# Router of a two-layer decoder step: logits as rows during the output product, choice and slots ahead of the softmax

## Chip, core and metric

One core of one Trainium2 chip. The time is the device time of one execution in microseconds, of a kernel that computes a whole inference step for 256 prompt tokens and 64 sample tokens (8 sequences of 8), in float32.

## What is computed

Two layers. Each normalises the tokens, runs a mixer (layer 0: retention and block-sparse attention, layer 1: a state-space scan), multiplies by an output matrix, adds to the residual, normalises again and runs a mixture of experts. The part that matters here, for a token row `t` after the second normalisation (the row times `1/rms`, times a gain per column):

```
lg = t @ w_rg                          # 4 groups
pg = softmax(lg); gi = argmax(lg); wg = pg[gi]
le = (t @ w_re).reshape(4, 4)[gi]      # the 4 experts of that group
top_p, top_i = top_k(softmax(le), 2)
gate = wg * top_p / sum(top_p)
h = silu(t @ w_g[e]) * (t @ w_u[e])    # 1024 x 512, for the two experts e
out = sum over e of gate[e] * (h @ w_d[e])
```

## The kernel before

The tokens lie turned: `hT` (residual) and `xnT` (normalised) have the 1024 model columns on partitions, as 8 pieces of 128, and the 320 tokens along the row. All five engines run programs of their own, written out by hand in the order in which they execute, and meet by semaphores; nothing reorders them.

`even_out_pe` (line 1127) and `odd_out_pe` (line 2367) are the output products. Each of 8 pieces `c` is summed in a PSUM bank; VectorE adds it to `hT` (lines 1145 and 2406), ScalarE squares the new `hT` piece (line 253), and TensorE multiplies the squares by ones into bank 7 (`norm_part_pe`, line 263), one piece behind the product. In layer 0 a piece is 12 matmuls in a row; in layer 1 two rounds of four pieces go over four weight slots, and the first four ones matmuls stand inside the second round. A float32 matmul runs as two passes, so the trace holds two records for each.

Then the path is one chain. ScalarE takes the root (line 255), VectorE the reciprocal (line 270) and the 8 pieces of `xnT` (line 273). `route_pe` (line 1183) multiplies `xnT` as stationary operand by the 20 router columns, for three token tiles and 8 pieces (line 1189). It also turns `xnT` back into token rows, six pieces through banks 3 and 4 (line 1197), which `route_act` copies to `xn_tok` (line 1220). VectorE (`route_dve`, line 1236) copies the logits (line 1262), does the softmax over groups and over experts with two exponentials on ScalarE (line 1216), and marks the first of equal maxima with `first_hot`, up to the one-hot `chosen` (lines 1284, 1286). TensorE counts the places of the chosen tokens with a triangle of ones (line 1203); VectorE makes slot numbers `slot_i` of it (lines 1296 to 1309).

`moe_pool` waits for the slots and for the token rows and scatters each row to its two slots in DRAM (line 1643, six indirect DMAs of up to 128 rows). ScalarE reads the rows of an expert back (line 1511), TensorE turns them (line 1439) and runs gate and up products (line 1453) and down products (line 1473). An expert has at most 64 slots in layer 0 and 96 in layer 1; the count is read back as `route_i`, and another path is there for more.

Weights of an expert are three loads of 2 MB on SP's queue, into six ring slots, two experts deep. Once the output product is done, SP loads expert 1 in layer 0 (expert 0 was loaded before) and experts 0 and 1 in layer 1. The loads for expert 2 and those after it wait in `experts_sp` (line 1712):

```
sp.wait_ge(sem("gu_ready"), 4 * e - 4 + UP * l)    # line 1717
expert_piece(sp, l, e, par, 0)
expert_piece(sp, l, e, par, 1)
sp.wait_ge(sem("down_done"), 8 * e - 8 + DN * l)
expert_piece(sp, l, e, par, 2)
```

## Time and profile before

| | us |
|---|---|
| runs, median (lowest to highest) | 1675.9 (1669.13 to 1676.91) |
| the profiled execution | 1667.68 |
| its span | 1666.0 |
| TensorE busy | 1411.2 (85%) |
| VectorE busy | 619.8 (37%) |
| ScalarE busy | 366.7 (22%) |
| POOL busy | 111.7 (7%) |

PE is TensorE's matmul row and PEld its weight loads; DVE is VectorE, ACT ScalarE, POOL GpSimd, SP the sync engine; a q behind an engine's name marks a DMA issue. A line of a view in order of time gives the start, the length, the engine, the line of the program, what is written from what, and how often; in brackets stands how long the engine sat idle before it and what ended that. In the tables of stretches the clock is the share of 2.4 GHz that TensorE was granted (0.50 is 1.2 GHz), and the DMA share is that of the 16 DMA engines. Busy shares are averages over the program; what a change in one stage is worth is read from that stage.

### The profile page before, as it was taken

Reading aid. Unit: us, or ns where it says so; the run is one execution under the profiler, and the core shown is the slowest. Engines: PE = TensorE matmul, PEld = TensorE weight load, DVE = VectorE, ACT = ScalarE, POOL = GpSimd, SP = SyncE. Lnnn points to the kernel's source line nnn. Section 1 sums busy time; section 2 is a strip of 40 time slices with the busy share of each in tenths; the row PEclk is TensorE's granted clock in tenths of the full one; section 3 lists DMA queues with packets and bytes.
Section 4 is the critical chain, followed back from the end, with each engine's and each line's share of the span. In section 5 each row is a group of like instructions: output and inputs, shape, how many; then the busy total and the mean of one; then the engine's idle time right before and its main releaser. Section 6 shows DMA issues by size and latency. Waiting matters only on the chain. (4 is left out here: it accounts for less than half of the span.)

```text
span 1666.0 us, 33341 instructions
## 1 busy us (share of the span) xinstructions
PE 1411.2 (85%) x13819; PEld 943.8 (57%) x13819; DVE 619.8 (37%) x1466; ACT 366.7 (22%) x954; POOL 111.7 (7%) x187
## 2 busy tenths in 40 slices
PE   5999878788889587777748999999889769999995
PEld 3434545456556455544536766666567546676674
DVE  3225167766511310100125778877810401111112
ACT  1011244544421100000003333443310110100011
POOL 0001102322210100000020000000000000000001
PEclk9999968777879588898978999999889779999997
DMA  9367348987861589999992445555240769999983
GB/s 315 136 248 252 126 133 272 313 291 247 315 240 37 190 296 396 397 386 397 392 283 66 112 146 161 162 169 180 100 138 1 293 220 394 396 384 388 383 321 115
DMA packets 198631, 407.74 MB, mean 245 GB/s; under 512 B 14632, under 2 KB 101401, under 8 KB 198425
## 3 DMA queue, kind: packets, MB, share of 16 engines
q1 hardware_dynamic: 163760, 333.21, 55.2%
q0 software_dynamic: 14880, 48.98, 8.8%
q10 hardware_dynamic: 19836, 23.36, 4.7%
q8 instruction: 113, 1.85, 0.5%
q14 instruction: 42, 0.34, 0.1%
HBM read 363.86 MB, written 41.64 MB: 243 GB/s over the span
## 5 line engine op out<-in xcount | busy, mean ns | idle before, releaser
L1453 PE MATMUL four<-ring,arena 128*32 128x256 f32 x4096 | 260.7, 410 | 67.3 <-issue 65.7
L1453 PEld LDWEIGHTS four<-ring,arena 128*32 128x32 f32 x4096 | 167.2, 118 | 152.1 <-issue 100.3
L1984 PE MATMUL four<-xnT,ring 128*128 128x320 f32 x768 | 215.9, 435 | 0.0
L1984 PEld LDWEIGHTS four<-xnT,ring 128*128 128x128 f32 x768 | 142.5, 190 | 62.0 <-issue 8.0
L1473 PE MATMUL bank<-ring,arena 128*32 128x256 f32 x2560 | 144.8, 380 | 5.1 <-issue 2.7
L1576 DVE TENSOR_TENSOR arena<-arena,four 128x128 f32<-128x128 f32 x64 | 18.5, 289 | 319.5 <-ACT arena L1519 319.5
L1473 PEld LDWEIGHTS bank<-ring,arena 128*32 128x32 f32 x2560 | 96.5, 110 | 43.4 <-issue 9.6
L1519 ACT ACTIVATE arena<-four 128x128 f32<-128x128 f32 x64 | 17.8, 278 | 333.6 <-PE four L1453 333.6
L766 DVE STREAM_TRANSPOSE ring<-ring 128x1024 f32<-128x1024 f32 x64 | 76.3, 1225 | 39.3 <-PE four L866 16.1
L808 POOL DMA_DIRECT2D ring<-in_cache_v x128 | 69.1, 540 | 223.0 <-issue 210.3
L343 PE MATMUL four<-ring,xnT 128*128 128x512 f32 x160 | 72.8, 611 | 0.0
L2383 PE MATMUL four<-ring 128*128 128x320 f32 x256 | 69.6, 432 | 0.0
L1586 DVE COPY arena<-bank 128x256 f32<-128x256 f32 x40 | 17.0, 425 | 119.0 <-PE bank L1473 119.0
L2383 PEld LDWEIGHTS four<-ring 128*128 128x128 f32 x256 | 48.6, 190 | 20.1
L1453 PE MATMUL bank<-ring,arena 128*32 128x256 f32 x1024 | 58.7, 379 | 0.0
L1135 PE MATMUL four<-catT,ring 128*128 128x320 f32 x192 | 55.6, 449 | 0.5 <-DVE catT L1084 0.5
L1439 PE MATMUL four<-ident,arena 64*128 64x64 f32 (+1 forms) x256 | 25.7, 244 | 32.7 <-DMA arena<-x_slots 32.7
L343 PEld LDWEIGHTS four<-ring,xnT 128*128 128x128 f32 x160 | 30.7, 195 | 39.5 <-issue 39.2
L1453 PEld LDWEIGHTS bank<-ring,arena 128*32 128x32 f32 x1024 | 40.8, 110 | 14.5
L2277 DVE SCALAR_TENSOR_TENSOR arena<-arena,cos 128x256 f32<-128x256 f32 x96 | 46.5, 485 | 3.4
L1135 PEld LDWEIGHTS four<-catT,ring 128*128 128x128 f32 x192 | 37.9, 198 | 17.0 <-issue 2.0
L1643 POOL DMA_INDIRECT x_slots<-arena,slot_i x12 | 11.5, 955 | 534.7 <-DVE slot_i L1309 531.6
(406 smaller groups left out, 1923.3 us busy)
## 6 DMA issues: line engine op xcount, KB each, us to landing
ring<-in_w_expert_down SPq DMA_DIRECT2D x32, 2048.0 KB, 12.8
ring<-in_w_expert_gate SPq DMA_DIRECT2D x32, 2048.0 KB, 13.6
ring<-in_w_expert_up SPq DMA_DIRECT2D x32, 2048.0 KB, 19.2
ring<-in_cache_k SPq DMA_DIRECT2D x128, 256.0 KB, 4.5
ring<-in_cache_v POOLq DMA_DIRECT2D x128, 256.0 KB, 5.8
ring<-in_w_in_even SPq DMA_DIRECT2D x9, 2048.0 KB, 15.9
ring<-in_w_in_odd SPq DMA_DIRECT2D x16, 1024.0 KB, 9.5
ring<-in_w_in_odd SPq DMA_DIRECT2D x16, 512.0 KB, 10.6
```

Source lines behind the costliest of these rows:

```text
L343: mm = pe.matmul(b[:, :], xnT[:, k, P * t:P * t + P], slot_k[n % N_SLOTS][:, k, :], start=(k == 0), stop=(k == KC - 1))
L766: dve.transpose(kT[:, 1024 * u:1024 * u + 1024], k_unit[u % 4]).then_inc(sem("kt_turned"), 1)
L808: eng.dma_start(dst[:, k, :], d[cache][0][bass.ds(page, 1)].rearrange("a s h e -> s (a h e)"))\
L1135: mm = pe.matmul(bank[c % 4][:, 0:NT], slot_f[W_OUT_SLOTS[k // 4]][:, k % 4, P * c:P * c + P], catT[:, k, :], start=(k == 0), stop=(k == 11))
L1439: mm = pe.transpose(bank[half][:, cap * c:cap * c + cap], x_rows[0:cap, par, P * (4 * half + c):P * (4 * half + c) + P], ident[0:cap, 0:cap])
L1453: mm = pe.matmul(bank[2 + s][pair_rows(p), 0:256].rearrange("p (q n) -> p q n", q=2), x_in[par][:, k, 32 * s:32 * s + 32], w[:, :, k, P * ...
L1473: mm = pe.matmul(bank[6 + n % 2][pair_rows(c), 0:256], hid_t[:, s, 32 * f:32 * f + 32], slot_f[3 * par + 2][:, f, 256 * c:256 * c + 256], ...
L1519: act.activation(sil_s[:, s, :], bank[2 + s][:, 0:P], ACT.Silu).then_inc(sem("sil_done"), 1)
L1576: dve.tensor_tensor(hid_s[e % 2][:, s, :], sil_s[:, s, :], bank[2 + s][:, P:2 * P], ALU.mult).then_inc(sem("hid_done"), 1)
L1984: mm = pe.matmul(bank[c % 3][:, 0:NT], w[:, k, P * (c % 4):P * (c % 4) + P], xnT[:, k, 0:NT], start=(k == 0), stop=(k == KC - 1))
L2277: own(dve.scalar_tensor_tensor(out=acc_p, in0=r[:, k:k + SEQ], scalar=w, in1=acc_p, op0=ALU.mult, op1=ALU.add))
L2383: mm = pe.matmul(bank[c % 4][:, 0:NT], slot_f[s][:, k, P * c:P * c + P], y_cat[:, 4 * s + k, :], start=(s == 0 and k == 0), stop=(s == 1 a ...
```

## The change

`gained` scales each new piece of `hT` by the gain alone, so `xnT` lacks the factor `1/rms`. `route_part_pe` adds one router matmul per piece behind the ones matmul, with the 20 router columns as stationary operand: the raw logits arise as 20 rows in bank 6 during the output product. Row 32 of `route_rows` takes the sum of squares. Three transposes bring logits and sums to token rows. The choice is made on raw logits (a positive factor per token changes no maximum), with `hot_of` in place of `first_hot`. `1/rms` is made for three columns and applied by ScalarE to the turned token rows. Counting takes 4 matmuls, not 9. Slots come ahead of the softmax, which follows with the factor on the shifted logits. `first_hot`, the 24 matmuls of line 1189 and the calls of `norm_act` and `norm_dve` ahead of both routers are gone; `odd_out_pe` and `odd_out_dve` call `route_part_pe` and `gained` as layer 0's functions do. The experts' code and SP's program are as before.

```diff
+        def gained(dve, own, l, c):
+
+            own.settle()
+            own.step_to(dve.tensor_scalar(xnT[:, c, 0:NT], hT[:, c, :], g_ffn[:, l, c:c + 1], None, ALU.mult),
+                        sem("xn_ready"), XN_BEFORE[1 + 2 * l] + c + 1)
+
+        def route_rows_act(act, own, l):
+
+            k = 1 + 2 * l
+            own(act.activation(part(16592, 1), eps[:, :], ACT.Sqrt))
+            for i, (c, cols, n) in enumerate(NORM_PARTS[k]):
+                act.wait_ge(sem("h_ready"), H_BEFORE[k] + i + 1)
+                own.step_to(act.activation(sq[:, c, cols], hT[:, c, cols], ACT.Square), sem("norm_sq"), SQ_BEFORE[k] + i + 1)
+            act.wait_ge(sem("norm_sum"), k)
+            own.step_to(act.copy(route_rows[32:33, 0:NT], bank[7][32:33, 0:NT]), sem("norm_root"), k + 1)
+
+        def route_setup_dve(dve, own):
+            own(dve.memset(route_rows, 0.0))
+            own(dve.memset(chosen_4[:, 3, :], 0.0))
+            for i in range(4):
+                own(dve.memset(order[:, :, i:i + 1], float(8 >> i)))
+
+        def route_part_pe(pe, l, c):
+            norm_part_pe(pe, 1 + 2 * l, c)
+            if c == 0:
+                pe.wait_ge(sem("wr_loaded"), 64)
+            pe.wait_ge(sem("xn_ready"), XN_BEFORE[1 + 2 * l] + c + 1)
+            mm = pe.matmul(bank[6][0:20, 0:NT], wr[:, l, c, :], xnT[:, c, 0:NT], start=(c == 0), stop=(c == KC - 1))
+            if c == KC - 1:
+                mm.then_inc(sem("routed"), 1)
...
-                    norm_part_pe(pe, 1, c - 1)
-            norm_part_pe(pe, 1, KC - 1)
+                    route_part_pe(pe, 0, c - 1)
+            route_part_pe(pe, 0, KC - 1)
 
         def even_out_dve(dve, own):
+            route_setup_dve(dve, own)
             for c in range(KC):
                 dve.wait_ge(sem("even_out"), c + 1)
                 own.step_to(dve.tensor_tensor(hT[:, c, :], hT[:, c, :], bank[c % 4][:, 0:NT], ALU.add), sem("h_ready"), KC + c + 1)
+                gained(dve, own, 0, c)
...
         def route_pe(pe, l):
-            pe.wait_ge(sem("wr_loaded"), 64)
-            for t in range(3):
-                for k in range(KC):
-                    if t == 0:
-                        pe.wait_ge(sem("xn_ready"), XN_BEFORE[1 + 2 * l] + k + 1)
-                    mm = pe.matmul(bank[0][:, 20 * t:20 * t + 20], xnT[:, k, P * t:P * t + P], wr[:, l, k, :],
-                                   start=(k == 0), stop=(k == KC - 1))
-            mm.then_inc(sem("routed"), 1)
-
-            for i, (t, half) in enumerate((t, half) for t in range(3) for half in range(2)):
+            def piece(i):
+                t, half = i // 2, i % 2
                 n = P if t < 2 else NS
                 to_bank(pe, l, i)
                 for c in range(4):
                     mm = pe.transpose(moved_in(i)[0:n, P * c:P * c + P], xnT[:, 4 * half + c, P * t:P * t + n], ident[:, :])
                 mm.then_inc(sem("moved"), 1)
 
-            pe.wait_ge(sem("route_step"), 5 * l + 3)
-            for t in range(4):
-                for u in range(min(t + 1, 3)):
-                    mm = pe.matmul(bank[1][:, 16 * t:16 * t + 16], earlier[:, :] if u == t else ones[:, :], chosen[:, u, :],
-                                   start=(u == 0), stop=(u == min(t, 2)))
+            pe.wait_ge(sem("norm_root"), 2 + 2 * l)
+            pe.wait_ge(sem("route_step"), route_step(l, ROWS))
+            for t in range(3):
+                mm = pe.transpose(bank[0][:, 33 * t:33 * t + 33], route_rows[:, P * t:P * t + P], ident[0:33, 0:33])
             mm.then_inc(sem("routed"), 1)
+            for i in range(4):
+                piece(i)
+            pe.wait_ge(sem("route_step"), route_step(l, CHOSEN))
+            pe.matmul(bank[1][:, 0:64], earlier[:, :], chosen_4.rearrange("p t e -> p (t e)"), start=True, stop=False)
+            for u in range(3):
+                mm = pe.matmul(bank[1][:, 16 * u + 16:64].rearrange("p (t e) -> p t e", e=16), ones[:, :],
+                               chosen[:, u, :].unsqueeze(1).to_broadcast([P, 3 - u, 16]), start=False, stop=(u == 2))
+            mm.then_inc(sem("routed"), 1)
+            for i in range(4, 6):
+                piece(i)
...
+            act.wait_ge(sem("route_step"), route_step(l, TOKENS))
+            own.step_to(act.activation(rs_tok, logit[:, :, 32:33], ACT.Sqrt, bias=eps[:, :], scale=1.0 / D_MODEL),
+                       sem("route_exp"), 3 * l + 1)
+            act.wait_ge(sem("route_step"), route_step(l, SCALES))
             for i in range(6):
                 t, n = i // 2, (P if i < 4 else NS)
                 act.wait_ge(sem("moved"), MOVES * l + i + 1)
-                own.step_to(act.copy(xn_tok[0:n, t, 512 * (i % 2):512 * (i % 2) + 512].rearrange("p (b i q) -> p b i q", b=2, i=2),
-                                     moved_in(i)[0:n, :].rearrange("p (b q i) -> p b i q", b=2, i=2)),
+                own.step_to(act.activation(xn_tok[0:n, t, 512 * (i % 2):512 * (i % 2) + 512].rearrange("p (b i q) -> p b i q", b=2, i=2),
+                                           moved_in(i)[0:n, :].rearrange("p (b q i) -> p b i q", b=2, i=2), ACT.Identity,
+                                           scale=rs_tok[0:n, t, :]),
...
+            def hot_of(eq, x, m):
                 step(dve.tensor_reduce(m, x, AX_X, ALU.max))
+                step(dve.tensor_tensor(eq, x, wide(m), ALU.is_equal))
+                step(dve.tensor_tensor(eq, eq, order, ALU.mult))
+                step(dve.tensor_reduce(rem, eq, AX_X, ALU.max))
+                step(dve.tensor_tensor(eq, eq, wide(rem), ALU.is_equal))
...
+            dve.wait_ge(sem("routed"), 3 * l + 1)
+            own.step_to(dve.tensor_copy(route_rows[0:20, 0:NT], bank[6][0:20, 0:NT]), sem("route_step"), route_step(l, ROWS))
+            dve.wait_ge(sem("routed"), 3 * l + 2)
+            own.step_to(dve.tensor_copy(logit, bank[0][:, 0:99].rearrange("p (t n) -> p t n", t=3)),
+                        sem("route_step"), route_step(l, TOKENS))
+            own.settle()
+            lg, le = logit[:, :, 0:4], by_group(logit[:, :, 4:20])
+            hot_of(rb, lg, mg)
+            dve.wait_ge(sem("route_exp"), 3 * l + 1)
+            own.step_to(dve.reciprocal(rs_tok, rs_tok), sem("route_step"), route_step(l, SCALES))
+            step(dve.tensor_tensor(by_group(r16), le, rb.unsqueeze(3).to_broadcast([P, 3, 4, 4]), ALU.mult))
             step(dve.tensor_reduce(rc, r16.rearrange("p t (g e) -> p t e g", g=4), AX_X, ALU.add))
+            hot_of(rd, rc, v)
+            step(dve.scalar_tensor_tensor(out=re_, in0=rd, scalar=-3.0e38, in1=rc, op0=ALU.mult, op1=ALU.add))
+            hot_of(rf, re_, v2)
             step(dve.tensor_tensor(rd, rd, rf, ALU.add))
+            step(dve.tensor_tensor(by_group(chosen), rb.unsqueeze(3).to_broadcast([P, 3, 4, 4]),
                                    rd.unsqueeze(2).to_broadcast([P, 3, 4, 4]), ALU.mult))
+            own.step_to(dve.memset(chosen[NS:P, 2, :], 0.0), sem("route_step"), route_step(l, CHOSEN))
+            own.settle()
+            dve.wait_ge(sem("routed"), 3 * l + 3)
+            step(dve.tensor_tensor(place, bank[1][:, 0:48].rearrange("p (t e) -> p t e", t=3),
+                                   number[:, 16 * l:16 * l + 16].unsqueeze(1).to_broadcast([P, 3, 16]), ALU.add))
+            step(dve.tensor_tensor(place, place, chosen, ALU.mult))
+            own(dve.tensor_reduce(hi, place, AX_X, ALU.max))
+            step(dve.tensor_reduce(lo, place, AX_X, ALU.add))
+            own(dve.tensor_tensor(lo, lo, hi, ALU.subtract))
+            own(dve.tensor_scalar(slot_i[:, 0, :].unsqueeze(2), hi, -1.0, None, ALU.add))
+            own.settle()
+            own.step_to(dve.tensor_scalar(slot_i[:, 1, :].unsqueeze(2), lo, -1.0, None, ALU.add), sem("route_step"), route_step(l, SLOTS))
...
+            for i, (e, x, m) in enumerate(((ra, lg, mg), (re_, rc, v))):
+                step(dve.tensor_tensor(e, x, wide(m), ALU.subtract))
+                own.step_to(dve.tensor_tensor(e, e, wide(rs_tok), ALU.mult), sem("route_step"), route_step(l, EXPS + i))
```

**Order on TensorE, behind the last group of the output product in layer 0.** `wr` holds the router columns, `xnT` the pieces. Before:

```order
L1135 MATMUL four<-catT,ring 128x320 x11
L263 MATMUL bank<-arena,ones 128x320 [waits norm_sq] x2
L1189 MATMUL four<-wr,xnT 128x20 [waits xn_ready,wr_loaded]
L1189 MATMUL four<-wr,xnT 128x20 [waits xn_ready] x7
L1189 MATMUL four<-wr,xnT 128x20 x16
L1197 MATMUL four<-ident,xnT 128x128 x4
```

Now, with the group ahead of the last one:

```order
L294 MATMUL bank<-arena,ones 128x320 [waits norm_sq]
L285 MATMUL bank<-xnT,wr 20x320 [waits xn_ready]
L1166 MATMUL four<-catT,ring 128x320 [waits h_ready]
L1166 MATMUL four<-catT,ring 128x320 x11
L294 MATMUL bank<-arena,ones 128x320 [waits norm_sq]
L285 MATMUL bank<-xnT,wr 20x320 [waits xn_ready]
L294 MATMUL bank<-arena,ones 128x320 [waits norm_sq]
L285 MATMUL bank<-xnT,wr 20x320 [waits xn_ready]
L1237 MATMUL four<-ident,arena 128x33 [waits route_step,norm_root]
```

The 24 router matmuls behind the product became eight, one behind each ones matmul, and three narrow transposes stand behind them.

**Order on TensorE, around the counting, in layer 0.** `earlier` is the triangle that counts. Before:

```order
L1197 MATMUL four<-ident,xnT 64x128 [waits moved_taken]
L1197 MATMUL four<-ident,xnT 64x128 x3
L1197 MATMUL bank<-ident,xnT 64x128 [waits moved_taken]
L1197 MATMUL bank<-ident,xnT 64x128 x3
L1203 MATMUL four<-arena,earlier 128x16 [waits route_step]
L1203 MATMUL four<-arena,ones 128x16
```

Now:

```order
L1231 MATMUL bank<-ident,xnT 128x128 x3
L1242 MATMUL four<-arena,earlier 128x64 [waits route_step]
L1244 MATMUL four<-arena,ones 128x48
L1244 MATMUL four<-arena,ones 128x32
L1244 MATMUL four<-arena,ones 128x16
L1231 MATMUL four<-ident,xnT 64x128 [waits moved_taken]
L1231 MATMUL four<-ident,xnT 64x128 x3
L1231 MATMUL bank<-ident,xnT 64x128 [waits moved_taken]
```

The last two pieces moved behind the counting.

## Rows read from the trace of the kernel before

**Rows 1.** VectorE in order of time: start us, us, line, tiles, count [idle before <-releaser]
```profile
535.84 0.49 DVE L1145 TENSOR_TENSOR hT<-hT,four 128x320 f32<-128x320 f32 x1 [6.51 <-PE four L1135]
...
551.80 0.22 DVE L1262 COPY arena<-four 128x60 f32<-128x60 f32 x1 [7.53 <-PE four L1189]
...
560.23 0.07 DVE L1286 MEMSET arena<- 64x16 f32 x1
...
564.49 0.17 DVE L1296 COPY arena<-four 128x16 f32<-128x16 f32 x1 [2.85 <-PE four L1203]
...
566.23 0.16 DVE L1309 CAST slot_i<-arena 128x3 int32<-128x3 f32 x1
...
1301.41 0.49 DVE L2406 TENSOR_TENSOR hT<-hT,four 128x320 f32<-128x320 f32 x1 [2.21 <-PE four L2383]
...
1328.72 0.17 DVE L1296 COPY arena<-four 128x16 f32<-128x16 f32 x1 [1.01 <-PE four L1203]
```

**Rows 2.** POOL in order of time, the scatter of layer 0 and of layer 1
```profile
566.67 1.04 POOL L1643 DMA_INDIRECT x_slots<-arena,slot_i  x1 [95.07 <-DVE slot_i L1309]
...
573.04 0.89 POOL L1643 DMA_INDIRECT x_slots<-arena,slot_i  x1 [0.30 <-issue]
...
1330.90 1.02 POOL L1643 DMA_INDIRECT x_slots<-arena,slot_i  x1 [436.54 <-DVE slot_i L1309]
```

**Rows 3.** PE in order of time, router and start of the experts, both layers
```profile
529.18 6.62 PE L1135 MATMUL four<-catT,ring 128*128 128x320 f32 x24
535.64 0.70 PE L263 MATMUL bank<-arena,ones 128*128 128x320 f32 x2
536.88 0.81 PE L263 MATMUL bank<-arena,ones 128*128 128x320 f32 x2 [0.54 <-ACT arena L253]
541.17 10.59 PE L1189 MATMUL four<-wr,xnT 128*128 128x20 f32 x48 [3.48 <-DVE xnT L273]
...
558.79 1.06 PE L1197 MATMUL bank<-ident,xnT 128*64 128x128 f32 x4
560.36 0.61 PE L1203 MATMUL four<-arena,earlier 128*128 128x16 f32 x2 [0.50 <-DVE arena L1286]
...
580.71 1.09 PE L1439 MATMUL four<-ident,arena 64*128 64x64 f32 x8 [16.33 <-DMA arena<-x_slots]
...
1326.43 0.40 PE L1203 MATMUL four<-arena,earlier 128*128 128x16 f32 x2 [0.50 <-DVE arena L1286]
...
1344.93 1.51 PE L1439 MATMUL four<-ident,arena 96*128 96x96 f32 x8 [16.32 <-DMA arena<-x_slots]
```

**Rows 4.** stretches: length, busy us of PE, PEld, DVE, ACT, POOL; clock; DMA; GB/s
```profile
500.00:536.00 36.00, 36.00 (x136) 25.30 (x134) 2.60 (x6) 2.35 (x5) 0.00 (x0) 1.00 0.00 0
560.00:565.00 5.00, 4.02 (x18) 3.92 (x18) 1.76 (x11) 0.47 (x1) 0.00 (x0) 0.50 0.00 0
620.00:700.00 80.00, 59.82 (x892) 39.03 (x887) 7.33 (x21) 5.48 (x17) 0.00 (x0) 0.88 1.03 392
1326.00:1330.00 4.00, 2.18 (x18) 2.09 (x18) 2.42 (x16) 0.54 (x1) 0.00 (x0) 0.93 1.02 409
1385.00:1500.00 115.00, 108.00 (x1899) 78.05 (x1894) 15.60 (x40) 11.60 (x34) 0.00 (x0) 1.00 1.03 390
```

**Rows 5.** SP's issues in order of time, around both routers
```profile
592.22 0.38 SPq L1709 DMA_DIRECT2D ring<-in_w_expert_gate  x1
...
1301.40 0.38 SPq L1709 DMA_DIRECT2D ring<-in_w_expert_gate  x1
...
1360.57 0.38 SPq L1709 DMA_DIRECT2D ring<-in_w_expert_gate  x1
```

**Rows 6.** ACT in order of time, the last piece of turned rows, layer 0
```profile
559.89 0.58 ACT L1220 COPY arena<-bank 64x512 f32<-64x512 f32 x1 [0.27 <-PE bank L1197]
```

**Rows 7.** landing of line 1511's reads, from 1335 to 1345 us
```profile
DMA to landing us min/median/max: 3.3/3.7/4.1
```

**Rows 8.** landing of line 1511's reads, from 1370 to 1600 us
```profile
DMA to landing us min/median/max: 6.9/7.9/8.2
```

More of the change, by code:

```diff
@@ L1154, in build @@
         gu = part(8320, 2, NT)
-        logit = part(16200, 3, 20)
+        logit = part(16200, 3, 33)
+        order = part(16552, 3, 4)
+        route_rows = part(8000, NTP)[0:33, :]
+        ROUTE_STEPS = 9
+        ROWS, TOKENS, SCALES, CHOSEN, SLOTS, FULL, EXPS, GATES = 1, 2, 3, 4, 5, 6, 7, 9
         ra, rb, rc, rd, re_, rf = (part(16300 + 12 * i, 3, 4) for i in range(6))
@@ L1159, in build @@
         r1 = [part(16520 + 3 * i, 3, 1) for i in range(10)]
+        rs_tok = r1[9]
         gate_T = part(16600, NT)
-        chosen, place = part(16920, 3, 16), part(16970, 3, 16)
-        counts = part(17020, 16)
+        chosen_4, place = part(16920, 4, 16), part(16986, 3, 16)
+        chosen = chosen_4[:, 0:3, :]
+        counts = part(17036, 16)
         xn_tok = part(0, 3, D_MODEL)
@@ L1241, in route_dve @@
             wide = lambda x, n=4: x.to_broadcast([P, 3, n])
-            def first_hot(eq, rem):
-                step(dve.tensor_scalar(rem, eq[:, :, 0:1], -1.0, 1.0, ALU.mult, ALU.add))
-                for i in range(1, 4):
-                    step(dve.tensor_tensor(eq[:, :, i:i + 1], eq[:, :, i:i + 1], rem, ALU.mult))
-                    if i < 3:
-                        step(dve.tensor_tensor(rem, rem, eq[:, :, i:i + 1], ALU.subtract))
-            def shifted_exp(x, m, i):
-                step(dve.tensor_reduce(m, x, AX_X, ALU.max))
-                own.step_to(dve.tensor_tensor(ra, x, wide(m), ALU.subtract), sem("route_step"), 5 * l + i + 1)
@@ L1256, in exp_sum_of @@
[L1256 to L1258 removed]
+            by_group = lambda x: x.rearrange("p t (g e) -> p t g e", g=4)
+            def hot_of(eq, x, m):
+                step(dve.tensor_reduce(m, x, AX_X, ALU.max))
+                step(dve.tensor_tensor(eq, x, wide(m), ALU.is_equal))
+                step(dve.tensor_tensor(eq, eq, order, ALU.mult))
+                step(dve.tensor_reduce(rem, eq, AX_X, ALU.max))
+                step(dve.tensor_tensor(eq, eq, wide(rem), ALU.is_equal))
@@ L1259, in exp_sum_of @@
+            def exp_sum_of(x, m, i):
+                dve.wait_ge(sem("route_exp"), 3 * l + 2 + i)
+                step(dve.tensor_reduce(m, x, AX_X, ALU.add))
                 step(dve.reciprocal(m, m))
-            dve.wait_ge(sem("routed"), 2 * l + 1)
-            step(dve.tensor_copy(logit, bank[0][:, 0:60].rearrange("p (t n) -> p t n", t=3)))
-            lg, le = logit[:, :, 0:4], logit[:, :, 4:20].rearrange("p t (g e) -> p t g e", g=4)
             mg, wg, rem, m2, v, v2, ts = r1[:7]
-            step(dve.tensor_reduce(mg, lg, AX_X, ALU.max))
@@ L1275, in route_dve @@
-            step(dve.tensor_tensor(rc, ra, wide(m2), ALU.mult))
-            step(dve.tensor_reduce(v, rc, AX_X, ALU.max))
-            step(dve.tensor_tensor(rd, rc, wide(v), ALU.is_equal))
-            first_hot(rd, rem)
-            step(dve.scalar_tensor_tensor(out=re_, in0=rd, scalar=-2.0, in1=rc, op0=ALU.mult, op1=ALU.add))
-            step(dve.tensor_reduce(v2, re_, AX_X, ALU.max))
-            step(dve.tensor_tensor(rf, re_, wide(v2), ALU.is_equal))
-            first_hot(rf, rem)
+            hi, lo = r1[7:9]
@@ new lines, in route_dve @@
+            own(dve.tensor_scalar(slot_i[:, 0, :].unsqueeze(2), hi, -1.0, None, ALU.add))
+            own.settle()
+            own.step_to(dve.tensor_scalar(slot_i[:, 1, :].unsqueeze(2), lo, -1.0, None, ALU.add), sem("route_step"), route_step(l, SLOTS))
+            step(dve.tensor_copy(counts, bank[1][:, 48:64]))
+            step(dve.tensor_reduce(most[:, 0:1], counts, AX_X, ALU.max))
+            own.step_to(dve.tensor_copy(route_i[:, 0:1], most[0:1, 0:1]), sem("route_step"), route_step(l, FULL))
@@ L1287, in route_dve @@
+            for i, (e, x, m) in enumerate(((ra, lg, mg), (re_, rc, v))):
+                step(dve.tensor_tensor(e, x, wide(m), ALU.subtract))
+                own.step_to(dve.tensor_tensor(e, e, wide(rs_tok), ALU.mult), sem("route_step"), route_step(l, EXPS + i))
+            exp_sum_of(ra, wg, 0)
+            exp_sum_of(re_, m2, 1)
+            step(dve.tensor_tensor(rc, re_, wide(m2), ALU.mult))
             step(dve.tensor_tensor(rc, rc, rd, ALU.mult))
@@ L1291, in route_dve @@
             step(dve.tensor_tensor(rc, rc, wide(ts), ALU.mult))
[L1292 to L1309 removed]
+            own.step_to(dve.tensor_tensor(by_group(gate_tok), rb.unsqueeze(3).to_broadcast([P, 3, 4, 4]),
+                                          rc.unsqueeze(2).to_broadcast([P, 3, 4, 4]), ALU.mult), sem("route_step"), route_step(l, GATES))
             own.settle()
```

59 lines of the change are left out of this document (16 added, 43 removed).

## The prediction

> **What bounds the kernel now.** I read the page for the shares, then each engine in order of time around the two routers, then the stretches' clock and DMA share, then landings of single transfers. Times below are the trace's; T0 is the start of the residual add behind the last output-product group: 535.84 us in layer 0, 1301.41 us in layer 1 [rows 1]. From T0 to the first scatter of token rows on POOL are 30.83 us in layer 0 (566.67) and 29.49 us in layer 1 (1330.90) [rows 1, 2]. In that time one engine hands to the next: TensorE's router matmuls alone take 10.59 us, VectorE then goes from the logit copy at 551.80 to the choice's last memset at 560.23 in 39 small steps (0.216 us each), TensorE counts places until VectorE takes over at 564.49, and the last slot is written at 566.39 [rows 1, 3]. The scatter and the first read of expert rows cost another 14.04 us in layer 0 and 14.03 us in layer 1 until TensorE starts on the experts (580.71, 1344.93) [rows 2, 3]. So T0 to the experts is 44.87 us and 43.52 us.
>
> This counts in full. Through the experts the DMA engines are busy all the time (share 1.03 at 392 and 390 GB/s) while TensorE has gaps in layer 0 (59.82 of 80 us) [rows 4]. The weight stream restarts only when expert 0's gate and up products are done: SP issues the next load at 592.22, 11.5 us after the experts' start, and at 1360.57 in layer 1, 15.6 us after it [rows 3, 5]. Whatever brings the experts' start forward brings the restart, and so the end of the stream, forward by the same time.
>
> **Added inside the output product.** Each of the eight 128-row pieces gets a matmul of 20 stationary columns and 320 moving ones, two passes of float32. A pass of 320 columns takes 0.269 us (24 passes from 529.18 to 535.64) [rows 3], so 0.54 us each. TensorE has no gap there (36.00 of 36.00 us, clock 1.00, that is 2.4 GHz) [rows 4], so seven of the eight lengthen the product: +3.8 us per layer. VectorE's scaling by the gain (at most the add's 0.49 us, which is as wide and has one operand more) [rows 1] stands behind the add and ahead of the next add, which is a group of matmuls away: 24 passes, 6.5 us, in layer 0; 8 passes, 2.2 us, in layer 1. So TensorE does not wait for it. If that cover were gone, each group would wait up to 0.9 us. The six memsets ahead of the product lie in the idle time before the first group.
>
> **From T0 to the scatter, anew.** The last ones matmul still starts at T0+1.04 and ends at T0+1.85 (536.88, 0.81 us) [rows 3]. With the eighth router matmul: 2.39. ScalarE copies the row of squares beside it. VectorE copies 20 rows of 320 columns out of PSUM; priced as the add of that width, 0.49 us [rows 1]: 2.95 with the hand-overs. Three transposes of 33 columns, bounded by the counting matmuls (18 passes in 4.13 us in layer 0, 2.29 us in layer 1, by the starts 560.36 to 564.49 and 1326.43 to 1328.72) [rows 1, 3], cost 0.4 to 0.7 us; the copy of 99 logits 0.22 us: 3.8. From there to CHOSEN VectorE has 22 steps where 39 stood: 22 x 0.216 = 4.75, so T0+8.55. The square root of three columns on ScalarE hides beside the first five steps; were it late, it would hold only the reciprocal and what follows. The counting is now 8 passes: 1.0 to 1.8 us by the same two rows, T0+9.6 to 10.4. Two branches follow. VectorE: 7 steps at 0.17 (11 steps from 564.49 to 566.39), slots at 10.8 to 11.6. TensorE: the last two pieces of the turned rows, now queued behind the counting. In layer 0 the last piece starts at 558.79 and ScalarE has it at 560.47, 1.68 us; the one ahead of it adds at most the 1.06 us of its four transposes [rows 3, 6]; at full clock perhaps 1.7 for both. That gives 11.1 to 12.9: the pieces, not the slots, are last. With 0.28 us for POOL to start (566.39 to 566.67), the first scatter stands at T0+11.4 to 13.2. I take 12.5: TensorE is mostly idle there, and the counting ran at 1.2 GHz in layer 0 (granted 0.50) and near 2.4 in layer 1 (0.93) [rows 4]. ScalarE's copies now multiply by a column; I price them as the copy, 0.58 us. Behind the new wait for the scales stand only these copies on ScalarE, and behind the wait for CHOSEN on TensorE only the counting and the last two pieces. SP's queue is untouched; POOL waits for the same two things as before.
>
> The softmax's remaining steps go behind the slots: 18 on VectorE, two exponentials on ScalarE with a table load, then the six steps that were there. At 0.216 us these are 5.2 us, beside the 14 us in which rows are scattered and read. Nobody waits for the gates before the outputs are weighed.
>
> **What becomes late next: the scatter meets the weights.** At T0 SP queues 6.3 MB in layer 0 and 12.6 MB in layer 1 (six loads from 1301.40 on) [rows 5]. At 409 GB/s [rows 4] that is 15.4 and 30.8 us. Before, the scatter began about when this was over; its 2.6 MB (2 x 320 rows of 4 KB) met free engines. At T0+12.5 it meets some 3 to 4 us of weights in layer 0, and the whole of the scatter lies under them in layer 1.
>
> No row here shows a scatter under a full weight queue. The bounds are nothing, and a scatter that lands only behind all the weights. The nearest row is the read of expert rows by ScalarE's queue: median 3.7 us to land when alone in layer 1, 7.9 us inside the weight stream [rows 7, 8]. I take an even share: 2.6 MB at 205 GB/s is 12.8 us where the free scatter took about 8 (six issues, 566.67 to 573.93), +4.8; and the first read lands 4.2 us later. So +9.0 us in layer 1, and +0.5 us in layer 0, where the scatter catches up once the weights are through.
>
> The Trainium skill says in "DMA: Bandwidth & Descriptors", section "Issuing engines are not separate DMA queues", that transfers started by different engines run on the same 16 DMA engines and interleave. It speaks against this change: by it the sum is the 18 us below; by the scatter rows alone, which are of free engines, it would be 28. The read of expert rows agrees with it (3.7 against 7.9 us).
>
> **The sum.** Layer 0: before 44.87; now 3.8 + 12.5 + 14.04 + 0.5 = 30.8; gain 14.0. Layer 1: before 43.52; now 3.8 + 12.5 + 14.03 + 9.0 = 39.3; gain 4.2. Together 18.2 us. The profiled execution took 1667.68 us and would become 1649.5. It lies 8 us under the median of the runs, 1675.9; the mean of the four known executions is 1672.4. I set the forecast on that mean: 1654 us.
>
> **Rivals.**
> - *No crowding.* POOL's rows are served at once and the first read too. For it: the scatter started beside the last weights in layer 1 and still took as long as in layer 0 (14.03 against 14.04 us). Against: the two landings. Gains 14.5 and 13.2: 1645 us. Chance 0.25.
> - *The scatter waits for all queued weights.* In layer 1 it moves from about T0+32, takes 6.4 us, and with landing and a free read (some 5 us) the experts start at T0+43.3; with 3.8 us that is 3.6 us lost. Layer 0 loses 1.1 of its gain. Gain 9.8: 1663 us. Chance 0.14.
> - *POOL cannot write its descriptors beside VectorE.* Now 24 steps of about 0.17 us stand beside the scatter; if each held POOL, 4.1 us per layer are lost: 1662 us. Against it: the first issue, with VectorE active, took 1.04 us, the last, with VectorE idle, 0.89 [rows 2]. Chance 0.04. The Trainium skill has this in "SBUF — State Buffer", section "SBUF: two separate sides": some VectorE operations lock a port that GpSimd needs to write descriptors. The trace shows at most 0.15 us of it.
> - *The change does not do what it says.* The new path has five hand-overs between engines that were not there; at 1 us each instead of 0.05 it gives back 5 us per layer. The gain is 8: 1664 us. Chance 0.05.
> - *Slower: the weight stream sets the pace by itself.* If the restart did not follow the experts' start but the end of the loads queued at T0, bringing the start forward gives nothing, and the seven matmuls per layer remain: +7.6, 1680 us. It decides once those loads end after expert 0's products. In layer 1 they end at about T0+40 with the scatter's and the reads' share, and the products at T0+35.5+15.6 = 51. Some 11 us would have to go. Chance 0.04.
>
> **How the numbers follow.** The forecast has 0.48. About 0.5% (8.4 us) is what a measurement of this kernel can tell from no change. No crowding at the short chain (11.4) and at the profiled execution's level would be 1637; waiting for all weights on the median's level 1666. I leave the outer part of the first and the slower case out: 1641 to 1667. Forecast, no crowding and most of the three small gains count as faster: 0.88; their rest is the same: 0.08; slower 0.04.
>
> **What would show it.** Right: 16 passes of a 20-column matmul on bank 6 in each output product; product groups 0.54 us further apart; the first scatter 11.4 to 13.2 us behind the last add; TensorE's wait for expert rows near 14 us in layer 0 and over 20 in layer 1; landings of the scatter in layer 1 well over 4.8 us. Wrong: the same 14 us in both layers (then 1645); scatter issues on POOL of 1.5 us or more; gaps between product groups; an expert stage that does not shift with its start; a last slot later than T0+13.

## The result: 0.5% faster, half of what was forecast

| | before | after |
|---|---|---|
| median of 20 runs each (lowest to highest), us | 1673.25 (1661.03 to 1677.1) | 1664.3 (1654.9 to 1670.18) |
| ratio, with its 95% interval | | 0.9946 [0.9929, 0.9963] |
| the profiled execution, and its span, us | 1667.68, 1666.0 | 1656.64, 1654.5 |
| TensorE, VectorE, ScalarE, POOL busy, us | 1411.2, 619.8, 366.7, 111.7 | 1397.8, 612.2, 368.3, 111.2 |

The time fell by 9 us where 18.2 were forecast. It lies in the range; the sign is right, the size is not. Runs of one kernel spread over 15 us, so marks inside the traces, counted from T0 (the start of the last residual add), say more than single times.

### The profile page after: what moved, and what is told of

It is laid out like the page before. It is cut to its first block and busy times, and to the rows that moved or that the text cites. A ratio compares the mean times of both kernels' runs of the same rounds, so it can differ in the third digit from the quotient of the medians.

```text
span 1654.5 us, 33201 instructions
## 1 busy us (share of the span) xinstructions
PE 1397.8 (84%) x13741; PEld 917.3 (55%) x13741; DVE 612.2 (37%) x1458; ACT 368.3 (22%) x956; POOL 111.2 (7%) x187
## 5 line engine op out<-in xcount | busy, mean ns | idle before, releaser
L1498 PE MATMUL four<-ring,arena 128*32 128x256 f32 x4096 | 259.4, 409 | 70.3 <-issue 68.7
L1498 PEld LDWEIGHTS four<-ring,arena 128*32 128x32 f32 x4096 | 165.0, 118 | 156.3 <-issue 105.1
L1484 PE MATMUL four<-ident,arena 64*128 64x64 f32 (+1 forms) x256 | 25.7, 244 | 44.4 <-DMA arena<-x_slots 44.4
L1498 PE MATMUL bank<-ring,arena 128*32 128x256 f32 x1024 | 58.6, 379 | 0.0
L1484 PEld LDWEIGHTS four<-ident,arena 64*128 64x128 f32 (+1 forms) x256 | 21.9, 145 | 48.4 <-issue 48.4
L1498 PEld LDWEIGHTS bank<-ring,arena 128*32 128x32 f32 x1024 | 39.9, 110 | 15.4
## 6 DMA issues: line engine op xcount, KB each, us to landing
ring<-in_w_in_odd SPq DMA_DIRECT2D x16, 512.0 KB, 10.8
```

What stands on the lines that cost most here:

```text
L1484: mm = pe.transpose(bank[half][:, cap * c:cap * c + cap], x_rows[0:cap, par, P * (4 * half + c):P * (4 * half + c) + P], ident[0:cap, 0:cap])
L1498: mm = pe.matmul(bank[2 + s][pair_rows(p), 0:256].rearrange("p (q n) -> p q n", q=2), x_in[par][:, k, 32 * s:32 * s + 32], w[:, :, k, P * ...
```

## The profile after

VectorE in order of time (start us, us, engine, line, operation, tiles, count, idle before and releaser): the last residual add of layer 0, the copy of the 20 raw logit rows, the last slots; then the last add of layer 1. They answer to [rows 1].

```profile
536.07 0.49 DVE L1177 TENSOR_TENSOR hT<-hT,four 128x320 f32<-128x320 f32 x1 [6.87 <-PE four L1166]
...
538.73 0.48 DVE L1308 COPY arena<-bank 20x320 f32<-20x320 f32 x1 [1.70 <-PE bank L285]
...
547.67 0.17 DVE L1337 TENSOR_SCALAR slot_i<-arena 128x3 int32<-128x3 f32 x1
...
1293.19 0.49 DVE L2452 TENSOR_TENSOR hT<-hT,four 128x320 f32<-128x320 f32 x1 [2.57 <-PE four L2428]
```

ScalarE's last scaled piece and the scatter on POOL, the latter answering to [rows 2]:

```profile
548.19 0.68 ACT L1264 ACTIVATE arena<-bank,arena 64x512 f32<-64x512 f32 x1 [0.17 <-PE bank L1231]
```

```profile
549.71 1.03 POOL L1688 DMA_INDIRECT x_slots<-arena,slot_i  x1 [79.41 <-DVE arena L1344]
...
556.06 0.89 POOL L1688 DMA_INDIRECT x_slots<-arena,slot_i  x1 [0.30 <-issue]
...
1306.79 1.02 POOL L1688 DMA_INDIRECT x_slots<-arena,slot_i  x1 [425.86 <-DVE arena L1344]
```

The chain did what was meant. From T0 to the first scatter are 13.64 us in layer 0 and 13.60 in layer 1, where 30.83 and 29.49 stood. The slots are there at 547.84 and the last scaled piece at 548.87: the pieces are last, as the prediction had it.

PE in order of time: one group of the output product with its ones and router matmuls, then the start of the experts in both layers (L1484, as in [rows 3]) with expert 0's first strip (L1498: the gate and up products of 32 of its rows, 64 passes).

```profile
489.45 0.72 PE L285 MATMUL bank<-xnT,wr 128*20 128x320 f32 x2
490.09 6.73 PE L1166 MATMUL four<-catT,ring 128*128 128x320 f32 x24
496.66 0.70 PE L294 MATMUL bank<-arena,ones 128*128 128x320 f32 x2
497.29 0.72 PE L285 MATMUL bank<-xnT,wr 128*20 128x320 f32 x2
497.93 6.73 PE L1166 MATMUL four<-catT,ring 128*128 128x320 f32 x24
504.50 0.70 PE L294 MATMUL bank<-arena,ones 128*128 128x320 f32 x2
...
565.61 1.08 PE L1484 MATMUL four<-ident,arena 64*128 64x64 f32 x8 [17.45 <-DMA arena<-x_slots]
567.37 6.18 PE L1498 MATMUL four<-ring,arena 128*32 128x256 f32 x64 [0.68 <-DVE arena L1617]
...
1332.24 1.51 PE L1484 MATMUL four<-ident,arena 96*128 96x96 f32 x8 [26.96 <-DMA arena<-x_slots]
1334.67 6.52 PE L1498 MATMUL four<-ring,arena 128*32 128x256 f32 x64 [0.92 <-DVE arena L1617]
```

The same strip in the kernel before, first in layer 0, then in layer 1:

```profile
582.48 5.26 PE L1453 MATMUL four<-ring,arena 128*32 128x256 f32 x64 [0.68 <-DVE arena L1572]
...
1347.36 5.11 PE L1453 MATMUL four<-ring,arena 128*32 128x256 f32 x64 [0.92 <-DVE arena L1572]
```

SP's first loads behind expert 0's products, both layers (as in [rows 5]), then four stretches, the first over the counting and the last turned pieces in layer 0 (length, busy us of PE, PEld, DVE, ACT, POOL; granted clock; DMA share; GB/s):

```profile
578.03 0.38 SPq L1754 DMA_DIRECT2D ring<-in_w_expert_gate  x1
...
1349.29 0.38 SPq L1754 DMA_DIRECT2D ring<-in_w_expert_gate  x1
```

```profile
545.07:548.07 3.00, 3.00 (x15) 2.41 (x14) 1.27 (x9) 0.68 (x1) 0.00 (x0) 0.50 1.02 408
565.00:573.00 8.00, 6.72 (x68) 4.01 (x72) 0.42 (x1) 1.66 (x2) 0.00 (x0) 0.53 0.15 42
1306.00:1330.00 24.00, 0.00 (x0) 0.00 (x0) 3.32 (x18) 1.60 (x3) 5.71 (x6) 0.50 1.02 408
1334.00:1341.00 7.00, 6.33 (x64) 3.31 (x64) 0.42 (x1) 1.28 (x1) 0.00 (x0) 0.53 0.37 116
```

Landing of layer 1's scatter in the kernel before (line 1643) and now (line 1688), and of the first two reads of its rows (line 1556, which answers to [rows 7]):

```profile
L1643 POOL DMA_INDIRECT x_slots<-arena,slot_i x6: 897/955/1023, 1330.9 to 1337.2; - x6
...
DMA to landing us min/median/max: 4.2/4.4/4.8
```

```profile
L1688 POOL DMA_INDIRECT x_slots<-arena,slot_i x6: 893/954/1020, 1306.8 to 1313.1; - x6
...
DMA to landing us min/median/max: 7.9/10.0/12.2
```

```profile
L1556 ACTq DMA_DIRECT2D arena<-x_slots x2: 339/390/442, 1325.4 to 1325.7; - x2
...
DMA to landing us min/median/max: 6.8/7.9/9.0
```

Each term of the sum can now be read, in us:

| | forecast, layer 0 / 1 | before | after |
|---|---|---|---|
| added ahead of T0 by the product | 3.8 / 3.8 | 0 | 5.05 / 5.05 |
| T0 to the first scatter | 12.5 / 12.5 | 30.83 / 29.49 | 13.64 / 13.60 |
| first scatter to the experts | 14.54 / 23.03 | 14.04 / 14.03 | 15.90 / 25.45 |
| experts to the restart of the weights | 11.51 / 15.64 | 11.51 / 15.64 | 12.42 / 17.05 |
| sum | 42.35 / 54.97 | 56.38 / 59.16 | 47.01 / 61.15 |

Layer 0 gains 9.4 us and layer 1 loses 2.0: 7.4 together, inside what the interval of the ratio allows (6.2 to 11.9 us). From the restart in layer 1 to the end of the span the two traces take the same (305.4 and 305.2 us), so what happens ahead of that restart counts in full. The profiled pair differs by 11.0 us (11.5 in the spans). The rest is not the change's as far as the traces show: in layer 0 the product starts 2.2 us earlier, and its first two groups, ahead of every added matmul, take 13.19 us where 15.84 stood at a granted clock of 0.83 (they take 14.50 in `wide_router` and 15.29 in `router_behind`); 0.9 us are lost between the layers.

## The experiments

My theory had four parts: the scatter and the reads of layer 1 lie under the six weight loads; the router matmuls cost more than their own passes; TensorE comes cold to the first strip; the chain is a little long. Each edit is on the changed kernel. Ratios are to the kernel before. The change by itself has 0.9946 [0.9929, 0.9963]: where a run's interval reaches into that one, what the edit gains over the change rests on the marks and not on the time.

**Crowding in layer 1.** `hold_l1` lets expert 1's loads wait for the scatter:

```diff
             for e in range(2):
+                if e == 1:
+                    sp.wait_ge(sem("rows_moved"), 144 + 96)
                 for q in range(3):
```

> Layer 1 alone: the three loads for expert 1 wait until the scatter has landed, so that only expert 0's 6.3 MB stand in SP's queue when the scatter starts, as in layer 0. Theory (the scatter and the first read lose bandwidth to the queued weights): the time from the first scatter to the experts' start in layer 1 falls from 25.45 us to about 16 (layer 0 of the changed kernel has 15.90 with 6.3 MB queued), the experts start some 9 us earlier, and the kernel takes about 9 us less than the changed one, ratio to before about 0.989. Rival 1 (the scatter is slow because POOL's descriptors or the DRAM writes are slow in this place, whatever SP has queued): 25 us stay, and the time does not move. Rival 2 (the held loads come too late for expert 1): the scatter falls to 16 us, but TensorE waits as long before expert 1's gate products, and the ratio stays near 0.9946.

Ratio 0.9892 [0.9849, 0.9935]. Its scatter lands like this, and its first turned row and restart stand here (PE, then SP):

```profile
L1688 POOL DMA_INDIRECT x_slots<-arena,slot_i x6: 894/957/1022, 1310.2 to 1316.5; - x6
...
DMA to landing us min/median/max: 4.7/4.9/5.5
```

```profile
1327.13 1.51 PE L1484 MATMUL four<-ident,arena 96*128 96x96 f32 x8 [18.48 <-DMA arena<-x_slots]
```

```profile
1343.29 0.38 SPq L1754 DMA_DIRECT2D ring<-in_w_expert_gate  x1
```

The landing goes back from 10.0 to 4.9 us, scatter to experts from 25.45 to 16.97, and the restart comes 46.73 us after T0 (1296.56) instead of 56.10. That is 9.4 us by marks and 9 by the ratios (whose intervals just touch): crowding of the scatter by the queued loads in layer 1 is shown. Whether they meet at the 16 DMA engines or in memory, no run separates.

This trace shows one thing more. In layer 0, where nothing was edited, the first scatter stands at T0+12.10 instead of 13.64, for the counting and the last pieces ran at a higher clock than in the changed kernel's trace (0.50 there):

```profile
547.57:550.57 3.00, 1.71 (x13) 1.31 (x13) 1.98 (x12) 1.73 (x3) 0.00 (x0) 1.00 1.02 418
550.57:553.57 3.00, 1.42 (x13) 1.15 (x12) 1.85 (x14) 1.97 (x3) 0.00 (x0) 0.73 1.02 407
```

**The router matmuls.** `wide_router` gives them 128 stationary columns, of which 108 are computed and never read; `router_behind` puts all eight behind the product. First the edit of `wide_router`, without the lines that lengthen and clear the memory behind `wr`:

```diff
...
-            mm = pe.matmul(bank[6][0:20, 0:NT], wr[:, l, c, :], xnT[:, c, 0:NT], start=(c == 0), stop=(c == KC - 1))
+            at = 160 * l + 20 * c
+            mm = pe.matmul(bank[6][:, 0:NT], wr_flat[:, at:at + P], xnT[:, c, 0:NT], start=(c == 0), stop=(c == KC - 1))
```

> The router matmul in the output product takes 128 stationary columns (the 20 and what lies behind them in memory; the rows behind the 20 are not read) instead of 20. Theory (a stationary operand of 20 columns uses another part of the array, and each change between it and the full one costs about 0.1 us, three per piece): the product's groups in layer 0 go from 7.84 us apart to 7.54, 6 groups and 2 layers, 3.6 us less than the changed kernel, ratio about 0.9925. Rival (the second semaphore wait per piece costs it, whatever the columns): 7.84 stay, and the time does not move.

Ratio 0.9921 [0.9888, 0.9953]. One group of `wide_router`:

```profile
498.43 0.70 PE L297 MATMUL bank<-arena,ones 128*128 128x320 f32 x2
498.97 0.70 PE L288 MATMUL bank<-xnT,wr 128*128 128x320 f32 x2
499.51 6.62 PE L1169 MATMUL four<-catT,ring 128*128 128x320 f32 x24
505.97 0.70 PE L297 MATMUL bank<-arena,ones 128*128 128x320 f32 x2
```

From start to start the ones matmul takes 0.54 us (0.63 in the changed kernel), the router 0.54 (0.64), the 24 passes 6.46 (6.57). So of the 0.84 us that a router matmul costs, 0.54 are its passes, as forecast, and 0.30 come with the narrow operand, spread over it and both neighbours. The rival, the second wait per piece, is out, for the wait is still there. The time by itself can't be told from the change's.

Then the edit of `router_behind`, where `route_mm_pe` is the router matmul of one piece with its waits:

```diff
         def route_part_pe(pe, l, c):
+            if c == KC - 1:
+                for i in range(KC - 1):
+                    route_mm_pe(pe, l, i)
             norm_part_pe(pe, 1 + 2 * l, c)
+            if c == KC - 1:
+                route_mm_pe(pe, l, c)
...
```

> The eight router matmuls stand behind the whole output product again, seven of them between the ones matmuls of the last two pieces; everything else as in the changed kernel. Theory (inside the product each costs 0.84 us, behind it 0.54 us, and one of them is hidden): groups 7.0 us apart again, so 5.0 us per layer less inside the product, and the logits' copy about 3.3 us later after the last add; 1.7 us less per layer, ratio about 0.9925. Rival (what counts is only how long the chain after the last add is): the time grows by 6 us, ratio 0.998.

Ratio 0.9899 [0.9863, 0.9936]. Groups are 7.00 us apart again, and the scatter starts at T0+16.77 and 16.84: 5.05 us won, 3.2 given. In layer 0 the later scatter meets fewer weights (14.28 us to the experts, not 15.90). By marks this beats the in-product form by 4.6 us in layer 0 (restart at T0+42.37) and 2.7 in layer 1 (T0+58.42). The edit's own part is the 1.9 and 1.8 us of product and chain, as expected, and the 1.6 and 0.3 us between scatter and experts; 1.1 and 0.6 are first strips that took less, and these move from run to run (below).

**The cold strip.** `warm_pe` keeps TensorE busy through the wait with unread matmuls, which the kernel does not need:

```diff
             pe.wait_ge(sem("moved_taken"), MOVES * l + 6)
+            for i in range((24, 42)[l]):
+                pe.matmul(bank[7][:, 0:NT], ones[:, :], xnT[:, i % KC, 0:NT], start=True, stop=True)
             turn_x(0, 0)
```

> The changed kernel with matmuls that nobody reads (24 in layer 0, 42 in layer 1, into bank 7, ones by 320 columns) behind the router, so that TensorE works while rows are scattered and read. Theory (expert 0's first strip loses time because TensorE was granted 1.2 GHz after its long wait): the first strip's 64 passes fall from 6.18 and 6.52 us to about 3.5, the first turn of expert rows from 1.08 and 1.51 us to 0.7 and 0.9, the restart of the weight stream comes 3 us earlier per layer, and the kernel takes 6 us less than the changed one, ratio about 0.991. Rival (the first strip is slow because it waits for rows or copies, not by the clock): the strip keeps 6 us and the time does not move. If the matmuls last longer than the wait, the wait for rows vanishes and the experts start later by the rest.

Ratio 0.9919 [0.9888, 0.995]. Layer 0's strip, and below it stretches of layer 0 and layer 1 (columns as above):

```profile
570.58 3.66 PE L1498 MATMUL four<-ring,arena 128*32 128x256 f32 x64 [0.68 <-DVE arena L1619]
```

```profile
570.00:574.00 4.00, 3.42 (x64) 2.39 (x64) 0.42 (x1) 1.34 (x2) 0.00 (x0) 1.00 0.25 72
1334.00:1337.00 3.00, 1.38 (x10) 0.70 (x8) 0.56 (x1) 0.98 (x2) 0.00 (x0) 1.00 1.03 306
1337.00:1340.00 3.00, 2.96 (x36) 2.01 (x40) 0.00 (x0) 0.78 (x1) 0.00 (x0) 0.64 1.03 360
```

In layer 0 the strip ran at 2.4 GHz and the restart came at T0+38.95, 3.0 us sooner. In layer 1 the clock fell in the middle of the strip (5.35 us), after 3 us in which TensorE was busy for 1.38. So it holds for layer 0 alone, and by the ratio the gain over the change cannot be told from none. How long the strip is without unread matmuls is in part chance: in the changed kernel and the eight runs here that have none it took from 4.98 to 6.53 us, and the 5.26 and 5.11 of the kernel before lie inside that.

**The hand-over to POOL.** `pool_order` swaps the two waits ahead of the scatter.

```diff
-            pool.wait_ge(sem("route_step"), route_step(l, SLOTS))
             pool.wait_ge(sem("moved_taken"), MOVES * l + 6)
+            pool.wait_ge(sem("route_step"), route_step(l, SLOTS))
```

> The changed kernel with the two waits ahead of the scatter swapped: first the one for the scaled token rows, then the one for the slots. In the changed kernel POOL starts 0.84 us after ScalarE's last piece; before it started 0.28 us after the slots. Theory (the gap is the sequencer going through two waits in turn, the later event being in the second): the gap falls to 0.3 to 0.5 us. Rival (the gap is the path from ScalarE's counter to POOL, whatever the order): 0.8 us again. Time within 1 us of the changed kernel either way.

One run, 1656.75 us. ScalarE's last piece in layer 1 (1307.56 + 0.68) is followed by POOL at

```profile
1308.53 1.02 POOL L1688 DMA_INDIRECT x_slots<-arena,slot_i  x1 [425.29 <-DVE arena L1344]
```

0.29 us later; in the changed kernel 0.84 us in layer 0 (548.87 to 549.71) and 0.80 in layer 1. The first scatter stands at T0+13.1 in both layers. The theory holds, and the later runs with the two waits swapped show 0.28 to 0.29 us again: half a microsecond per layer is the order of two waits.

**All mended together.** `hold_warm` adds to `hold_l1` a hold of expert 1's down load in layer 0, and 22 and 27 unread matmuls ahead of the first turned row with one more behind it. The edit of the down load:

```diff
             expert_piece(sp, 0, 1, 1, 1)
+            sp.wait_ge(sem("rows_moved"), 96)
             expert_piece(sp, 0, 1, 1, 2)
```

> Three edits on the changed kernel, on top of each other: in layer 1 the loads of expert 1 are held back until the token rows have landed (as in hold_l1), in layer 0 its down load is held back in the same way, and TensorE is kept busy with 22 and 27 unread matmuls of the width of a token tile ahead of the first turned piece, and one behind it, which the kernel does not need. Theory (the missing time was crowding of the scatter plus a cold first strip, and these add): first scatter to the first turned token row 14 to 15 us in layer 0 (15.9 in the changed kernel) and about 17 in layer 1 (25.4); the 64 passes of the first strip 3.5 to 3.8 us in both layers (6.2 and 6.5); the weight stream restarts 38 us after the last residual add in layer 0 (42.0) and 43 to 44 in layer 1 (56.1); ratio about 0.983. Rival A (the clock is refused in layer 1 whatever TensorE did before): first strip of layer 1 stays above 5 us, ratio about 0.986. Rival B (the held loads come too late for expert 1): its first matmuls wait for weights, the restart is no earlier than in hold_l1, ratio 0.989 or more.

Ratio 0.9909 [0.9879, 0.9938] where about 0.983 was expected: a miss. Layer 0 takes 17.32 us from scatter to experts, more than without the hold, though its scatter now lands in 3.8 us (5.5 in the changed kernel). The first two reads of rows show why:

```profile
L1559 ACTq DMA_DIRECT2D arena<-x_slots x2: 480/545/610, 571.4 to 571.9; - x2
...
DMA to landing us min/median/max: 6.8/7.5/8.2
```

They and the held load start at the same moment (571.43), and the two reads took 4.0 us in the changed kernel. What the scatter won, the reads lost. The strips stayed at 5.35 and 5.20 us; the unread matmuls had ended 2.3 and 2.5 us before the rows came.

**Hold until the reads have landed.** `hold_reads` has both holds, without the unread matmuls, on a later event:

```diff
+            sp.wait_ge(sem("x1_rows"), 16)
             expert_piece(sp, 0, 1, 1, 2)
...
+                if e == 1:
+                    sp.wait_ge(sem("x1_rows"), 128 + 16)
```

> On the changed kernel: expert 1's three loads in layer 1, and its down load in layer 0, are issued only when the first two reads of token rows have landed (hold_l1 and hold_warm let them go when the scatter had landed, and the first read then took 4.7 us in layer 0 and 5.8 in layer 1 beside them, against 3.7 and 3.3 alone). Theory (crowding is all of the excess between scatter and experts, and the first read is its second half): first scatter to the first turned token row 14.0 to 14.5 us in layer 0 (15.9 in the changed kernel) and 14.5 to 15 in layer 1 (25.4; hold_l1 17.0); restart of the weight stream 40.0 to 40.5 us after the last residual add in layer 0 (42.0) and 44 to 45 in layer 1 (56.1; hold_l1 46.7); ratio about 0.987. Rival (expert 1's loads now land too late): expert 1's first strip waits for its weights, and the restart comes no earlier than in hold_l1; ratio 0.989 or more.

(The expectation's 4.7 us for the first read of layer 0 in `hold_warm` is a misreading: the trace has 6.8.) The marks come out as expected: 13.90 and 14.83 us from scatter to experts, restart at T0+40.22 and 43.97. The time does not: ratio 0.9917 [0.9886, 0.9948], no better than `hold_l1`. In layer 1 the gate load of expert 3, one behind the restart, stands at T0+66.36 (63.70 in `hold_l1`), for expert 1's first strip waits for its weights (the up load lands at 1350.1) and then runs slowly, where in `hold_l1` it took 3.64 us without a wait:

```profile
1350.20 5.34 PE L1498 MATMUL four<-ring,arena 128*32 128x256 f32 x64 [3.54 <-issue]
```

What the start won, a late weight stream took back, which is the rival's mechanism, though the restart itself came earlier than in `hold_l1`.

**Combinations.** `hold_reads_wide` and `hold_reads_behind` add the wide operand or the router behind the product, each with the swapped waits.

> hold_reads, the router's stationary operand 128 columns wide (as in wide_router), and POOL's two waits swapped (as in pool_order). Theory: 6 x 0.3 = 1.8 us per layer for the operand and 0.5 us per layer for the wait, 4.6 us under hold_reads; ratio about 0.984. Rival (the product is hidden by something that ends later): within 1 us of hold_reads.

> hold_reads, all eight router matmuls behind the output product (as in router_behind), and POOL's two waits swapped. Theory: 5.05 us less product per layer against a first scatter 3.2 us later, and 0.5 us for the wait: 2.35 us per layer, 4.7 us under hold_reads, equal to hold_reads_wide within 1.5 us; ratio about 0.984. With the loads held, the later scatter no longer meets fewer weights, so nothing more than that. Rival (the in-product form is worth its price): above hold_reads.

Ratios 0.987 [0.9835, 0.9905] and 0.9852 [0.982, 0.9884]; medians 1645.58 and 1642.62 us beside 1665.45. Both lie under `hold_reads` (1653.41 in the same series), by 7.8 and 10.8 us where 4.6 and 4.7 were expected; which of them is better can't be told. Part of the excess is seen in layer 1 of `hold_reads_behind`: the scatter starts 2.7 us later after T0 than in `hold_reads`, but the gate load of expert 3 stands at T0+66.65 beside 66.36, so the late start cost 0.3 us there. With `hold_warm` as the base the wide operand gave 0.986 [0.983, 0.9891] and the router behind the product, with 21 and 24 unread matmuls, 0.9853 [0.9828, 0.9877], both without the swapped waits; 0.981 and 0.980 to 0.982 were expected, so both missed, as their base had.

Last, `hold_mix_behind` is `hold_reads_behind` with layer 1's hold as in `hold_l1`.

> hold_reads_behind, but in layer 1 expert 1's loads go as soon as the scatter has landed (as in hold_l1), not when the first reads have. In hold_reads and hold_reads_behind the experts of layer 1 started earlier, but the next gate load but one stood later: 66.4 and 66.7 us after the last residual add against 63.7 in hold_l1, since expert 1's weights came late. Theory (in layer 1 the weight stream is the bound once the scatter is clear of it, so each microsecond of holding costs one): experts' start about 2 us later after the first scatter than in hold_reads_behind (17 against 15.1), but the gate load of expert 3 at 64.5 to 65.5 us after the last residual add instead of 66.7, and the time 1 to 2 us under it; ratio about 0.984. Rival (the reads decide, not the stream): gate load of expert 3 later than 66.7.

The experts start 16.52 us after the first scatter (14.10 in `hold_reads_behind`; the expectation's 15.1 was TensorE's idle time), and still the gate load of expert 3 stands at T0+65.70, not 66.65, a little later than expected. By this mark the stream decides and is worth 1 us; the times can't tell it. Ratio 0.9849 [0.9822, 0.9877], 1642.34 us beside 1666.46: some 24 us under the kernel before and, by the ratios, 16 under the change.

## Why the prediction was right in its sign and wrong in its size

- **"So seven of the eight lengthen the product: +3.8 us per layer" failed.** 0.54 us per matmul was the price of its passes alone. Measured are 0.84 us for each of the six that lie ahead of T0: 5.05. (I had counted seven; the seventh stands in the gap of 0.54 us ahead of the last ones matmul.) `wide_router` shows the missing 0.30. Two layers: 2.5 us.
- **"I take an even share" failed in size.** The mechanism was right and is shown by `hold_l1`. Layer 1: +11.4 instead of +9.0, for the scatter held its reads up by 8.0 us (18.6 from first scatter to first read, 10.6 before), not 4.8, and the read lost 3.5 where 4.2 were set. The 2.6 MB in 18.6 us are 141 GB/s of 408, a third and not half; and the 8 us that I set for the free scatter cover its issues alone, while it took 10.5 and 10.6 us to the first read. Layer 0: +1.9 instead of +0.5, and none of it is left in `hold_reads` (13.90 us from scatter to experts). Together 3.8 us. The rival in which the scatter waits for all weights would have had layer 1's experts at T0+43.3; they came at 39.05, about halfway from the forecast's 35.5.
- **"Whatever brings the experts' start forward brings the restart forward by the same time" failed by 0.9 and 1.4 us in this profile.** The strip of 64 passes took 6.18 and 6.52 us, at a granted clock of 0.53, where 5.26 and 5.11 stood. At 2.4 GHz it is 3.66. No term held this. But it moves from run to run (5.00 and 4.98 us in `pool_order`), so no run shows how much of these 2.3 us, if any, belongs to the change.
- **T0 to the first scatter, 12.5, came to 13.6: 2.2 us for both layers.** Some 0.6 us of each 1.1 is the clock: the counting and the last two pieces ran at 1.2 GHz in both layers (granted 0.50), the slow end of the forecast, while I had taken the middle; `hold_l1` has 12.10 in the layer where they ran faster. The other 0.5 is POOL, which starts 0.84 and 0.80 us after the last piece, not 0.28, as `pool_order` shows. Scaled pieces take 0.68 us, not the copy's 0.58. The bounds were also added up wrongly: the parts named there give 11.6 to 13.4, not 11.4 to 13.2.
- These four make 10.8 us, and 18.2 - 10.8 = 7.4, the gain by marks. The first two (6.3 us) and POOL's start (1.1 us) are shown by runs of their own; the clock's part (3.4 us) comes and goes between runs. The rest held: no wait on VectorE in the product (TensorE busy 36.00 of 36.00 us there), an expert stage that shifts with its start, the softmax hidden.
- Rivals: "no crowding" is out (10.0 us landings). POOL's issues took 0.89 to 1.03 us beside VectorE's steps, as before, so that rival is out too; the rule of the Trainium skill in "SBUF — State Buffer", section "SBUF: two separate sides", has no effect that these rows show. The slower rival did not come about, but something near it showed in `hold_reads`, where loads held longer made expert 1 wait for its weights.
- The rule in "DMA: Bandwidth & Descriptors", section "Issuing engines are not separate DMA queues", of the Trainium skill agrees with the trace: under SP's loads a landing of POOL's scatter in layer 1 took 10.0 us where it had taken 4.4, and 4.9 in `hold_l1`.

Not settled: why the clock fell in layer 1 of `warm_pe` but not in `hold_warm_wide` and `hold_warm_behind`, whose strips there took 3.66 us (and 5.43 and 5.39 in layer 0, where `warm_pe` has 3.66). Not tried: smaller weight loads ahead of the scatter, or fewer and larger scatters.

## What to carry to other kernels

A short chain that starts a transfer earlier also moves it under other transfers: list what is queued at that time, and hold back the loads whose use is late, until the rows behind which others wait have landed, but no longer than the stream can spare. Work put into the gaps of a bound engine has no gap to hide in; count how often it comes, and price its neighbours too. Here the same eight matmuls with a 20-column operand were cheaper behind the product than inside it, by 1.8 to 1.9 us per layer; against the 128-column form inside it the times don't tell.

## What the runs showed of the hardware

- A 20-column stationary operand between 128-column ones cost 0.30 us more per group of output product than a 128-column one, though it does less (7.84 us in the changed kernel, 7.54 in `wide_router`).
- With two semaphore waits ahead of it POOL started 0.80 to 0.84 us after the later event when that stood in the second wait, and 0.28 to 0.29 us after it when it stood in the first (`pool_order`).
- Transfers in flight together slowed each other: beside a held load freed by the scatter's landing, the reads of rows took 7.5 us in layer 0 (`hold_warm`), and 4.0 in the changed kernel.
